# Block 0's mixer of a hybrid decoder written as a program of its own on every engine

## What was changed

Blocks 1 to 3 keep their code. Block 0's mixer becomes one written-out order of instructions on each engine.

- Its 39 weight chunks go through 15 slots: the 4 of the weight ring and the 11 tiles of the v ring, which is not in use yet. The first gather of v waits until block 0 has used its last chunk. Constants and parameters are loaded separately, in order of use.
- The first norm's root is put on the diagonal of the matrix that turns x, in place of a scaled copy.
- The levels work in two groups of two heads. The identity product is gone; TensorE forms only the correction, and VectorE adds it to the inverse kept in SBUF. GpSimd makes the masks of levels 2 to 6.
- The state space part applies its phases with two more VectorE operations per part and half as many products by TensorE.
- The output projection is done part by part as each head group ends: state space, attention, then DeltaNet.
- The second norm's root is not applied to the projected rows: residual times gain is turned and projected in halves, and the root is applied when the scores are copied out. The first ranking starts from one head's query block.
- The ordered steps of the other stages (tables, convolution, attention) are interleaved anew.

```diff
+FIRST_LOADS = [("qkv0", 0), ("qkv1", 0), ("qkv0", 1), ("qkv1", 1), ("qkv2", 0), ("qkv2", 1), ("u", 0), ("u", 1),
+               ("z", 0), ("z", 1), ("v0", 0), ("v0", 1), ("v1", 0), ("v1", 1), ("q0", 0), ("q0", 1), ("q1", 0),
+               ("q1", 1), ("k0", 0), ("k0", 1), ("k1", 0), ("k1", 1), ("glu", 0)]
+FIRST_LOADS += [(f"out{b}", half) for half in (1, 0) for b in range(4)]
+FIRST_LOADS += [(f"wq{b}", half) for b in range(4) for half in range(2)]
+FIRST_AT = {name: n for n, name in enumerate(FIRST_LOADS)}
...
+FIRST_SLOTS = WRING + VRING
+FIRST_LAPS = len(range(0, NC, FIRST_SLOTS))
...
+    def first_slot(name, half):
+
+        n = FIRST_AT[name, half]
+        lap, slot = divmod(n, FIRST_SLOTS)
+        if slot < WRING:
+            return wring[:, slot, :, :], w_in[slot], 16 * (lap + 1)
+        return vring[:, slot - WRING, :].rearrange("p (k c) -> p k c", k=4), f_in[slot - WRING], 16 * (lap + 1)
...
+    def turns_of(lv):
+
+        return [(5, 3, 4), (4, 5, 3), (3, 4, 5)][(lv - 1) % 3]
...
+        def first_load(n):
+            name, half = FIRST_LOADS[n]
+            if n >= FIRST_SLOTS:
+                sp.wait_ge(chunk_done.sem, FIRST_USE[FIRST_LOADS[n - FIRST_SLOTS]] + 1)
+            tile, landed, _ = first_slot(name, half)
+            sp.dma_start(flat(tile), weights_of(0, name, half)).then_inc(landed.sem, 16)
+
+        at = CST["lev"][0]
         sp.dma_start(h[:, 0, :], x[0, 0:P, :]).then_inc(x_in[0].sem, 16)
-        sp.dma_start(cst[:, 0:CST["perm"][0]], cst_d[:, 0:CST["perm"][0]]).then_inc(cst_in.sem, 16)
-        params(0)
-        for i in range(NI):
+        sp.dma_start(cst[:, 0:at], cst_d[:, 0:at]).then_inc(cst_in.sem, 16)
+        sp.dma_start(cols[:, :], cols_d[0, :, 0:HELD_COLS]).then_inc(cols_in.sem, 16)
+        for n in range(4):
+            first_load(n)
+        sp.dma_start(rows[:, :], rows_d[0, :, 0:HELD_ROWS]).then_inc(rows_in.sem, 16)
+        for n in range(4, 8):
+            first_load(n)
+        sp.dma_start(sa[:, 1024:1536], cols_d[0, :, HELD_COLS:HELD_COLS + 512]).then_inc(c_in.sem, 16)
+        sp.dma_start(cst[:, at:CST["perm"][0]], cst_d[:, at:CST["perm"][0]]).then_inc(lev_in.sem, 16)
+        for n in range(8, 12):
+            first_load(n)
+        sp.dma_start(keysT[:, :, :].rearrange("p h n -> p (h n)"), keys_d[0, :, :]).then_inc(keys_in.sem, 16)
+        sp.dma_start(g2_0, rows_d[0, :, HELD_ROWS:NROWS]).then_inc(first_g2_in.sem, 16)
+        sp.dma_start(h[:, 1, :], x[0, P:2 * P, :]).then_inc(x_in[1].sem, 16)
+        for n in range(12, NC):
+            first_load(n)
+        for i in range(1, NI):
...
+            def products(lv):
+                a, b, _ = turns_of(lv)
+                ML = ML1 if lv == 1 else later_masks[lv - 2]
+                for g, o in enumerate((a, b)):
+                    if lv == 1 and g == 0:
+                        pe.wait_ge(ml_ready.sem, 1)
+                        pe.wait_ge(ti_ready.sem, 1)
+                    elif lv > 1 and g == 0:
+                        pe.wait_ge(mask_pool.sem, lv - 1)
+                        pe.wait_ge(inv_ready.sem, 2 * lv - 3)
+                    elif lv > 1:
+                        pe.wait_ge(inv_ready.sem, 2 * lv - 2)
+                    for hd in (2 * g, 2 * g + 1):
+                        ins = mm(B[o][:, hd * P:(hd + 1) * P], ML[:, hd, :], TI[:, hd, :])
+                    ins.then_inc(x_done.sem, 1)
+
+            def updates(lv):
+                a, b, c = turns_of(lv)
+                if lv > 1:
+                    pe.wait_ge(tit_ready.sem, lv - 1)
+                if lv < LEVELS - 1:
+                    for g, o in enumerate((c, a)):
+                        pe.wait_ge(xm_ready.sem, 2 * lv - 1 + g)
+                        for hd in (2 * g, 2 * g + 1):
+                            ins = mm(B[o][:, hd * P:(hd + 1) * P], TIT[:, hd, :], XM[:, hd, :])
+                        ins.then_inc(ti_done.sem, 1)
+                else:
+                    pe.wait_ge(xm_ready.sem, 2 * lv)
+                for hd in range(HEADS):
+                    ins = mm(B[b][:, hd * P:(hd + 1) * P], XM[:, hd, :], TIT[:, hd, :])
+                ins.then_inc(tit_done.sem, 1)
...
+            pe.wait_ge(x_in[0].sem, 16)
+            pe.wait_ge(diag_ready.sem, 1)
+            for half in range(2):
+                for k in range(4):
+                    ins = mm(B[half][:, k * P:(k + 1) * P], h[:, 0, (4 * half + k) * P:(4 * half + k + 1) * P], diag)
+                ins.then_inc(tr_done.sem, 1)
+            pe.wait_ge(trT_ready.sem, 1)
+            cols_fill("qkv0", 0, B[4][:, 0:256], True)
+            cols_fill("qkv1", 0, B[4][:, 256:512], False)
...
+            pe.wait_ge(*dec_ready(0, 1))
+            bu_of(0, B[0])
+            bu_of(1, B[1]).then_inc(bu_done.sem, 1)
+            rows_fill("v1", 1, B[7][:, 256:512], range(4), False)
...
+            products(1)
+            updates(1)
+            y_of(2)
+            products(2)
+            updates(2)
+            y_of(3)
...
+            pe.wait_ge(tit_ready.sem, LEVELS - 1)
+            for hd in range(HEADS):
+                ins = mm(B[a][:, hd * DK:(hd + 1) * DK], TIT[:, hd, :], nat[:, 512 + hd * DK:512 + (hd + 1) * DK])
+            ins.then_inc(solve_done.sem, 1)
+            pe.wait_ge(trT_ready.sem, 2)
+            rows_fill("out0", 0, out_block(0), (2, 3), True, False)
+            pe.wait_ge(*unew_ready(0, 1))
+            for hd in range(HEADS):
+                ins = mm(B[c][:, hd * DK:(hd + 1) * DK], QK[:, hd, :], unew[:, hd * DK:(hd + 1) * DK])
+            ins.then_inc(gout_done.sem, 1)
+            pe.wait_ge(*kd_ready(0, 1))
+            for g in range(2):
+                ins = mm(B[b_][:, 256 + g * P:256 + (g + 1) * P], kd[:, g * P:(g + 1) * P], unew[:, g * P:(g + 1) * P])
+            ins.then_inc(state_done.sem, 1)
+            for b in range(1, 4):
+                rows_fill(f"out{b}", 0, out_block(b), (2, 3), b == 2, False)
+            pe.wait_ge(ahn_ready.sem, 1)
+            part((4, 5, 6, 7), B[0])
+            pe.wait_ge(trT_ready.sem, 3)
+            for b in range(3):
+                rows_fill(f"out{b}", 1, out_block(b), range(4), False)
+            pe.wait_ge(*mix_ready(0, 1))
+            part((0, 1), B[2][:, 256:512])
+            rows_fill("out3", 1, out_block(3), range(4), False)
+            pe.wait_ge(trT_ready.sem, 4)
+            for b in range(3):
+                rows_fill(f"out{b}", 0, out_block(b), (0, 1), False)
+            pe.wait_ge(hg_ready.sem, 1)
+            for k in range(4):
+                ins = mm(B[4][:, k * P:(k + 1) * P], hn[:, k * P:(k + 1) * P], perm)
+            ins.then_inc(tr_done.sem, 1)
+            rows_fill("out3", 0, out_block(3), (0, 1), False)
+            pe.wait_ge(trT_ready.sem, 5)
+            cols_fill("wq0", 0, B[6][:, 0:128], True, (0,), False, h2T)
+            cols_fill("wq0", 0, B[1][:, 0:128], True, (1,), True, h2T)
+            pe.wait_ge(hg_ready.sem, 2)
+            for k in range(4):
+                ins = mm(B[5 - k // 2][:, k % 2 * P:(k % 2 + 1) * P], hn[:, (4 + k) * P:(5 + k) * P], perm)
+                if k % 2:
+                    ins.then_inc(tr_done.sem, 1)
+            pe.wait_ge(turned_dve.sem, 2)
+            pe.wait_ge(trT_ready.sem, 6)
+            cols_fill("wq0", 1, B[6][:, 0:128], True, (0,), False, h2T).then_inc(q0_done.sem, 1)
+            pe.wait_ge(rstd_ready.sem, 1)
+            mm(B[7][:, 256:257], perm, rstd).then_inc(turned_rstd.sem, 1)
+            cols_fill("wq0", 1, B[1][:, 0:128], True, (1,), True, h2T)
+            pe.wait_ge(keys_in.sem, 16)
+            pe.wait_ge(q0_ready.sem, 1)
+            first_scores((0,), (4, 5))
...
+            def inverse(lv):
+                a, _, c = turns_of(lv)
+                for g, o in enumerate((c, a)):
+                    dve.wait_ge(ti_done.sem, 1 + 2 * lv - 1 + g)
+                    hs = slice(2 * g, 2 * g + 2)
+                    V.tensor_tensor(TI[:, hs, :], TI[:, hs, :], heads4(B[o])[:, hs, :], ALU.add
+                                    ).then_inc(inv_ready.sem, 1)
+
+            def inverse_turned(lv):
+                dve.wait_ge(tit_done.sem, lv)
+                V.tensor_tensor(TIT, TIT, heads4(B[turns_of(lv)[1]]), ALU.add).then_inc(tit_ready.sem, 1)
...
+            V.drain().then_inc(cst_ready.sem, 1)
+            for _ in range(8):
+                step()
+            silu(0, 0, 4, B[6])
+            step()
+            silu(0, 4, 6, B[7])
+            step()
+            dve.wait_ge(lev_in.sem, 16)
...
+            for _ in ssm_of(1):
+                pass
+            for _ in ssm_of(2):
+                pass
+            dve.wait_ge(*z_tanh(0, 1))
+            V.scalar_tensor_tensor(zg, zg, 1.0, zbuf, ALU.add, ALU.mult)
+            fence()
+            V.scalar_tensor_tensor(heads64(zg), heads64(zg), 0.5, bc(row("gng")[:, None, :], [P, HEADS, DK]),
+                                   ALU.mult, ALU.mult)
+            last = ssm_of(3)
+            next(last)
```

(107 more changed lines are left out.)

620 lines of the change are left out of this document (532 added, 88 removed).

## The computation

```python
for layer in range(DEPTH):                                   # DEPTH = 2
    hn = rms_norm(h, norm1_g[layer])
    qkv_a, z_a, a_a, b_a, u_s, q_c, k_c, v_c = jnp.split(hn @ w_in[layer], split_at, axis=-1)
    o_a = gdn_mixer(qkv_a, z_a, a_a, b_a, ...)    # gated DeltaNet: conv, silu, l2 norm, chunked delta rule
    o_b = s5_mixer(u_s, ...)                      # diagonal complex state space model, gelu, GLU
    o_c = diff_attn_mixer(q_c, k_c, v_c, ...)     # causal differential attention
    h = h + jnp.concatenate([o_a, o_b, o_c], axis=-1) @ w_out[layer]
    h = h + peer_ffn(rms_norm(h, norm2_g[layer]), peer_wq[layer], peer_keys[layer], peer_u[layer], peer_v[layer])
return rms_norm(h, final_g)

def peer_ffn(x, wq, keys, u_tab, v_tab):          # 8 heads, 2 x 128 sub-keys, top 16
    q = (xt @ wq).reshape(...)
    s = jnp.einsum('bthpd,hpnd->bthpn', q, keys)
    sv, si = lax.top_k(s, PEER_TOPK)
    ...                                           # 16 x 16 candidate pairs, their top 16: expert, gate
    act = jax.nn.gelu(jnp.einsum('bthkd,btd->bthk', u_tab[expert], xt))
    return jnp.einsum('bthk,bthkd->btd', gate * act, v_tab[expert])
```

## Where the time went without the edit

| | |
|---|---|
| median of 3 runs | 1703.06 us |
| profiled execution, its own time | 1702.16 us |
| its span | 1700.4 us |
| granted TensorE clock, mean | 0.769 |
| busy: TensorE / VectorE / ScalarE / GpSimd | 983.3 / 1099.9 / 302.2 / 984.3 us |
| moved by DMA | 628.69 MB, mean 370 GB/s |
| HBM read over the span | 626.34 MB |

### Its profile

One profiled execution on the slowest core, in us unless ns is written; L12 is line 12 of the kernel. 1 busy time (PEld: TensorE's weight loads), 2 busy tenths in 40 slices (PEclk: granted clock), 3 DMA queues, 4 the chain that ended last, 5 costly groups with the idle time before them and its releaser, 6 DMA issues.

```text
span 1700.4 us, 19147 instructions
## 1 busy us (share of the span) xinstructions
PE 983.3 (58%) x5988; PEld 589.2 (35%) x5988; DVE 1099.9 (65%) x2833; ACT 302.2 (18%) x839; POOL 984.3 (58%) x1028
## 2 busy tenths in 40 slices
PE   5887576585472434789763437678764433333344
PEld 5766565443350102665441005465442000000000
DVE  6531796687556699788647666778747667676540
ACT  4432242132020001323210003123211000000000
POOL 0000462467766667566766777365766777777764
PEclk9998788797886667899877668799876666665557
DMA  6313897799999999999999999999999999999996
GB/s 240 115 62 112 291 419 280 284 341 417 420 418 419 419 416 377 419 410 419 419 420 419 419 419 419 386 399 348 386 419 419 420 420 419 420 419 419 420 419 282
DMA packets 172613, 628.69 MB, mean 370 GB/s; under 512 B 19168, under 2 KB 19168, under 8 KB 172512
## 3 DMA queue, kind: packets, MB, share of 16 engines
q0 software_dynamic: 147456, 536.94, 78.2%
q1 hardware_dynamic: 25056, 90.53, 14.1%
HBM read 626.34 MB, written 1.05 MB: 369 GB/s over the span
## 4 chain that ended last, share of the span: by engine, by line
DMA 28%; DVE 19%; PE 19%; issue 18%; POOL 11%; DVEq 3%; ACT 2%; POOLq 0%; ACTq 0%; SPq 0%
DMA uring<-in_u_tab,small 22%; PE ps L434 18%; DVE uring L1307 8%; POOL uring L1718 6%; POOL vring L1718 6%; DMA vring<-in_v_tab,small 4%; DMA uring<-in_v_tab,small 1%; DVE sel L1267 1%; DVE small L1233 1%; ACT gd L1392 0%; DVE sel L1271 0%; DVE small L1275 0%; PE ps L437 0%; DVE small L1254 0%; DVE small L1244 0%
## 5 line engine op out<-in xcount | busy, mean ns | idle before, releaser
L1307 DVE CUSTOM_DVE_ANT_0 uring<-uring,ps 128x1024 f32<-128x1024 f32 x512 | 619.4, 1217 | 366.3 <-DMA uring<-in_u_tab,small 346.7
L1718 POOL DMA_INDIRECT uring<-in_u_tab,small x512 | 494.0, 965 | 416.8 <-DVE small L1283 185.3
L1718 POOL DMA_INDIRECT vring<-in_v_tab,small x502 | 480.7, 958 | 276.1 <-issue 133.3
L434 PE MATMUL ps<-vring,wmat 128*32 128x512 f32 x2008 | 370.3, 865 | 462.7 <-DMA vring<-in_v_tab,small 393.4
L434 PEld LDWEIGHTS ps<-vring,wmat 128*32 128x32 f32 x2008 | 72.3, 138 | 705.2 <-issue 660.2
L434 PE MATMUL ps<-hnT,wring 128*128 128x128 f32 x1536 | 192.0, 283 | 7.7 <-DMA wring<-in_w_blocks 3.4
L434 PEld LDWEIGHTS ps<-hnT,wring 128*128 128x128 f32 x1536 | 181.5, 196 | 23.8 <-issue 9.4
L434 PE MATMUL ps<-wring,hnT 128*128 128x256 f32 x448 | 111.5, 400 | 3.2 <-DMA wring<-in_w_blocks 2.4
L434 PEld LDWEIGHTS ps<-wring,hnT 128*128 128x128 f32 x448 | 86.6, 201 | 27.7 <-issue 9.8
L434 PE MATMUL ps<-gd 128*128 128x128 f32 x544 | 73.0, 284 | 20.3 <-ACT gd L1392 20.3
L434 PEld LDWEIGHTS ps<-gd 128*128 128x128 f32 x544 | 68.3, 196 | 40.6 <-ACT gd L1392 25.4
(11 more groups left out here) (281 smaller groups left out, 1115.9 us busy)
## 6 DMA issues: line engine op xcount, KB each, us to landing
wring<-in_w_blocks SPq DMA_DIRECT2D x152, 512.0 KB, 7.0
uring<-in_u_tab,small POOLq DMA_INDIRECT x512, 12.0
vring<-in_v_tab,small POOLq DMA_INDIRECT x502, 12.2
wring<-in_cols SPq DMA_DIRECT2D x4, 512.0 KB, 6.6
sa<-in_rows SPq DMA_DIRECT2D x4, 512.0 KB, 5.7
h<-in_x SPq DMA_DIRECT2D x2, 512.0 KB, 5.2
keysT<-in_keys SPq DMA_DIRECT2D x2, 512.0 KB, 9.5
rows<-in_rows SPq DMA_DIRECT2D x2, 486.0 KB, 8.1
```

The source lines that it names most:

```text
L434: return nc.tensor.matmul(o, a, b, start=start, stop=True, skip_group_check=True)
L1307: V.tensor_tensor_reduce(row_, row_, xp, 1.0, 0.0, ALU.mult, ALU.add, dots[:, j:j + 1]).then_inc(dot_done.sem, 1)
L1718: nc.gpsimd.indirect_dma_start(dst, None, table, bass.IndirectOffsetOnAxis(ap=index, axis=0)).then_inc(done.sem, 16)
```

## Timing with the edit

The edit saved 1.5% of the run time.

The changed kernel took 1677.93 us, the median of 8 runs (1666.99 to 1681.41), against 1702.72 us for the kernel before in the same jobs (10 runs). The ratio is 0.9845, with a 95% interval of 0.9821 to 0.9869: faster. The two medians differ by 24.8 us; the ratio stands for 26. The profiled execution took 1673.4 us, its span is 1671.4 us and its granted clock 0.776. The move is clearly to the faster side, but about half of what was forecast (1648 us, 55 us less).

What follows compares the result with a forecast made beforehand. Gathers at some 419 GB/s set the pace after a start without gathers, which lies wholly on the path. First gather near 131 us, 55 earlier, with about 1515 us following it: 1648 us predicted, between 1633 and 1668.

Steps and rivals of the forecast that it cites:

- the time follows the first gather one for one: Behind the first gather: the rest, about 1515 us, follows that gather at whatever time it comes.
- the time of the first gather: End of block 0's start: first gather issued near 131 us and not 185.75, 55 us earlier.
- Ahead of the levels: Start to level 1: TensorE's fills move under VectorE's tables, VectorE becomes the bound, first additions come near 80 us.
- From DeltaNet's rows to the ranking: Block 0, 145.3 us to the first ranking at 175.5: these 30 us become about 11.
- the output projection shrink to its last part: Block 0 behind DeltaNet's output: the projection's 16.5 us of products shrinks to about 3.
- From level 1's first addition to DeltaNet's rows: Block 0's levels and solve: additions from near 80 us, levels end near 103, DeltaNet's output near 110; 30 us.
- 3 to 4 us a level: Block 0's levels: without the identity product and in two groups, each level takes 3 to 4 us.
- The ranking: The first ranking, just ahead of the first gather: it keeps its 10 us.
- The rival: Whole kernel: the start gains little and block 1's mixer holds back gathers, 1712 us; slower 0.03, within 0.2% 0.03.
- the new order waits on itself: Block 0's start, part of the rival: the new order waits on itself, so the start gains little; slower 0.03.
- the clock falls: Part of the rival: the clock falls, so the start gains little; time 1712 us, slower 0.03.
- block 1's mixer holds back its gathers: Behind the start, part of the rival: block 1's mixer, started in another phase, delays its gathers; 1712 us, slower 0.03.

Runs made afterwards that it cites:

- the six variants: The changed kernel with input products ahead (1666.47 us), masks left out (1667.41), both (1667.54), fills ahead too (1664.71), projection behind the last part (1684.35), old levels (1677.38).
- the best variant: The changed kernel with input products and the fills of u (second half), z and v (first block) moved ahead in TensorE's list; 1664.71 us, ratio 0.9793.

## Looking back

### Why the prediction was right in its side and too large in its size

**What made the kernel faster.** Block 0's mixer stands alone at the start, and the gathers follow it at a pace of their own. The first gather moved from 185.8 to 156.6 us, and behind it both kernels take the same, 1514.6 and 1514.8 us. So the change's 29 us in the profile (25 in the medians, 1702.7 to 1677.9) are all of the start. This step of the forecast, that the time follows the first gather one for one, held; that it held to 0.2 us is luck, since the traces of the six variants, with the same code there, took 1509 to 1521 us behind theirs.

**The step that failed: the time of the first gather.** It was forecast at 131 us and came at 156.6. Two terms of the sum were wrong, and two were right.

*Ahead of the levels (15.5 us of the miss).* The forecast had TensorE's fills, the input projections that follow the tables, disappear under VectorE's tables, took VectorE as the bound from then on, and put the first addition of level 1 near 80 us. It came at 95.5. The forecast's own rows spoke against it: ahead of the levels the kernel before had 68 us of work for TensorE and 54.7 for VectorE, and no term of the sum stands for TensorE's work or its waits. The traces show the path. Level 1's first addition comes 10.9 us after VectorE begins part 2 of the state space work (its parts are numbered 0 to 3), in every trace that has this addition, and part 2 begins when TensorE's list gets to its input product. In the changed kernel TensorE starts at 6.6 us, has 65.9 us of work up to there, and waits 12.2 us in between, for the convolution's activation, the gates' broadcast and part 1: with VectorE's 10.9 us that gives the 95.5. The order made for the purpose did not shorten these waits: they were 10.6 us before.

One run measured what they cost. With fills and input products moved ahead into TensorE's waits, all still computed, the waits were 6.6 us, the first addition of level 1 came at 88.8 us, the first gather at 149.9, and the kernel took 1664.7 us, 0.9793 of the kernel before. So 6.7 of the 15.5 us are shown by a run. The other 8.8 are an estimate from its trace: 6.6 us of waits are left, and without any wait the addition would come at 88.8 - 6.6 = 82.2 us, which leaves 2.2 for the work itself. Even a TensorE that never waits would not have made 80.

*VectorE's own waits were a symptom.* It stood still for 8.5 and 2.9 us ahead of parts of the state space work, and GpSimd's masks stretched its operations by 3.8 us; together that is 15.2 us, close to the delay, and it looked like the whole answer. It was not. With the input products moved ahead alone the first gather came 4.1 us earlier (152.5); with the masks left out alone (levels 2 to 6 then use level 1's mask) 2.0 us; with both 4.2 us, and VectorE then waited 10.6 us in one place for TensorE's fills of q and k and the input products behind them. In the run with the input products moved ahead TensorE waited nowhere from 49.6 us to that place: idle times on one engine add up to a delay only as long as the engine that they wait for is not full.

*From DeltaNet's rows to the ranking (10 us of the miss).* The forecast had the output projection shrink to its last part, 3 us, and this way take 11 us; it took 21.2, where it was 32.9. Part by part, a projection hides only what arrives early. Attention's rows, half of its products, were ready at 121.7 us and DeltaNet's at 125.1, so 48 of the 64 product entries still ran behind. With all products put behind the last part the gather came 5.1 us later, so the new order is worth 5.1 us at most and not the 13.5 that the forecast had; about 2.5 of the 5.1 are a lower granted clock in that trace (0.76 from DeltaNet's rows to the first residual, 1.00 in the changed kernel's). VectorE's last residual addition, before and then after:

```profile
161.88 1.22 DVE L1121 TENSOR_TENSOR h<-h,ps 128x1024 f32<-128x1024 f32 x1 [19.30 <-PE ps L434]
```
```profile
139.62 0.69 DVE L1872 TENSOR_TENSOR h<-h,ps 128x512 f32<-128x512 f32 x1 [1.93 <-PE ps L517]
```

From its start to the ranking it takes 6.7 us (139.6 to 146.3) and took 13.6 before (161.9 to 175.5). The root moved to the scores, the work in halves and the first head's own query block together give these 6.9 us, by the traces; none was undone by itself.

*What was right.* From level 1's first addition to DeltaNet's rows the forecast had 30 us, and it took 29.6. But that is in part luck. The forecast had 3 to 4 us a level; from level 1's first addition to that of level 6, at 119.0 us, it takes 23.5 us for five levels, 4.7 each. The forecast had 23 us for the same way, which at 3 to 4 us would be six or seven levels: too low a price and too many levels made up for each other. And little of the gain is the levels' new form: with the identity product, all four heads at once and ScalarE's copies put back, the gather came only 4.4 us later. The ranking kept its 10.3 us, as forecast.

**The gain by parts.** By the traces, 8.3 of the 29.2 us lie ahead of the inverse's first turn (92.9 and 84.5 us), 9.2 between it and the solve that follows the last level (44.4 and 35.2 us long), and 11.7 between DeltaNet's rows and the ranking (32.9 and 21.2). The 8.3 are almost all TensorE's earlier start: its first product is at 6.6 us and not at 14.4, since it waits for a diagonal matrix and not for a scaled copy of x, and the norm itself starts sooner. Its work up to the turn fell by 2.1 us (67.9 and 65.8) and its waits rose by 1.6. That is a reading of the traces and was not undone. Of the 9.2 the new levels are 4.4, by undoing them. Of the 11.7 the projection part by part is 5.1 at most, by undoing it, and the path behind the last residual 6.9, by the traces. The clock has a share in it: in the kernel before the projection's 64 entries took 16.5 us, 0.26 each, at a granted clock of 0.83 in that stretch, and at the changed kernel's 0.23 and clock of 1.00 they would have taken 14.5 us, 2 us less, by estimate. What the 15 slots and the new interleaving are worth by themselves was not taken apart.

**The rival.** The forecast named as the way to the other side that the new order waits on itself, that the clock falls, and that block 1's mixer holds back its gathers. The first came in part: TensorE's waits ahead of the levels, behind its start, are 12.2 us and were 10.6. The clock took nothing back: between level 1's first addition and the first gather it was 1.00, where it was 0.90 and 0.83 in the stages that the kernel before spent there. Ahead of them it was 0.93, and 0.96 before; but the run with the projection behind the last part had 0.95 in the same list and its addition at the same time (95.6 us). Nor did block 1's mixer: the stretch behind the first gather is as long as before, with a clock of 0.76 and 0.75.

### What to carry to other kernels

When a stage is rewritten by hand on all engines, give each engine's work a term of its own in the forecast of a milestone: when the busiest engine can start, its work up to the milestone, and what another engine must still do behind that. Here that is 6.8 us of start, 64.5 of TensorE's work and 10.9 of VectorE's, in the trace of the best variant: 82.2 us with no wait at all, against a forecast of 80. Then look in the traced list of that engine for waits with ready work behind them: each is a place where a step that needs nothing can go, and moving five fills and three input products gave 6.7 us with nothing left out. Look, too, at when that engine starts at all: here 7.8 us were gained in front of its first product. An output that is consumed part by part gains only as much as its second to last part is early.

### What the runs showed of the hardware

GpSimd's work slows VectorE's. While GpSimd multiplied tiles of 128x512 numbers (6.72 us for five), VectorE's 128x256 operations with both inputs in SBUF took 1.13, 1.49 and 1.54 us, and 0.42 without GpSimd's work; four scans took 2.28 us and not 1.37. An operation of the same stretch with one input in PSUM kept its 0.69 us. The Trainium skill, in "GPSIMD Engine Reference", section "Specifications", says that GpSimd's SBUF interfaces are shared with VectorE and that instructions with two SBUF inputs contend; the traces agree, and add the size: 2.7 to 3.7 times longer for the plain operations. Here it moved the first gather by 2.0 us, and by 0.1 us where VectorE had time to wait (152.5 and 152.4 us, with the input products moved ahead).
